# A depthwise convolution split between two engines, conditioning products on four column tiles, and expert products in output halves

### What is the reference?

```python
def conformer_conv(h, w_pw1, b_pw1, w_dw, b_dw, ln_g, ln_b, w_pw2, b_pw2):
    u = h @ w_pw1 + b_pw1                      # 1024 -> 2048
    a, g = jnp.split(u, 2, axis=-1)
    v = a * jax.nn.sigmoid(g)
    v = dwconv(v, w_dw, b_dw)                  # 31 taps, each channel by itself
    v = jax.nn.silu(layernorm(v, ln_g, ln_b))
    return v @ w_pw2 + b_pw2
...
def first_block(...):
    sc, scc = jax.nn.silu(c), jax.nn.silu(c_ctx)
    for i in range(2):
        mod_lat = (sc @ ada_w[i] + ada_b[i])[:, None, :]     # ada_w[i]: 1024 x 6144
        mod_ctx = scc @ ada_w[i] + ada_b[i]
        sh1, sc1, g1, sh2, sc2, g2 = jnp.split(mod_lat, 6, axis=-1)
...
def expert_choice_moe(h, w_router, w_gate, w_up, w_down):    # 16 experts, 1024 x 1024 each
    cap = CAPACITY_FACTOR * S // N_EXPERTS                   # 64 tokens an expert
    aff = jax.nn.softmax((h @ w_router).astype(jnp.float32), axis=-1)
    gates, idx = lax.top_k(aff.swapaxes(1, 2), cap)
    xin = jax.vmap(lambda hb, ib: hb[ib])(h, idx)
    a = jnp.einsum("becd,edf->becf", xin, w_gate)
    b = jnp.einsum("becd,edf->becf", xin, w_up)
    y = jnp.einsum("becf,efd->becd", jax.nn.silu(a) * b, w_down)
    y = y * gates.astype(y.dtype)[..., None]
    out = jax.vmap(lambda ib, yb: jnp.zeros((S, D), yb.dtype).at[ib].add(yb))(
        idx.reshape(B, -1), y.reshape(B, -1, D))
    return out
```

### What was edited?

In `pw1` the last four channel chunks are convolved on TensorE: eight shifted copies of 32 channels are laid on the partitions by DMA (four shifts) and by the free offset (eight steps), VectorE builds diagonal tap matrices, and four column tiles take 32 channels each. VectorE keeps four chunks. The conditioning products run on the same four column tiles, 2048 weight columns of one contraction chunk a round; the second half of the second block's conditioning moves to the stages `qkv` (first loads) and `rope`. The expert products put the two halves of the output on two column tiles, so that nothing is left to be summed; turns become transposes of 128 x 128, the scatter works on halves of 64 rows, and ranks and gates are broadcast by matmuls over the 16 expert rows on TensorE rather than by DMA from memory.

```diff
+PE_CHUNKS = 4
+DVE_CHUNKS = KD - PE_CHUNKS
+SHIFTS, SHIFT = 4, 8
...
-    def multiply(self, pe):
-        prog, PS = self.prog, self.prog.PS
-        pe.nop().then_inc(self.kept, 2)
-        with pe.Fori(0, self.rounds) as i:
-            for b in range(2):
-
-                pe.wait_ge(self.kept, 2 * i + b + 1)
-                for half in range(2):
-                    pe.wait_ge(self.landed[2 * b + half], 16 * i + 16)
-                    for k in range(HALF_K):
-                        last = pe.matmul(PS[0:2, b, 0:512], prog.SC[:, HALF_K * half + k, :],
-                                         self.ring[:, 2 * b + half, k * 512:(k + 1) * 512],
-                                         start=(half == 0 and k == 0), stop=(half == 1 and k == HALF_K - 1))
...
+    def load_first(self, sp):
+        for n in range(ADA_RING):
+            self.load(sp, n)
+
+    def load_rest(self, sp):
+        for n in range(ADA_RING, KD * self.rounds):
+            sp.wait_ge(self.used, n - ADA_RING + 1)
+            self.load(sp, n)
+
+    def multiply_round(self, pe, i):
+        if i >= 1:
+            pe.wait_ge(self.kept, i)
+        for k in range(KD):
+            n = KD * i + k
+            pe.wait_ge(self.landed[n % ADA_RING], 16 * (n // ADA_RING + 1))
+            for j in range(4):
+                last = pe.matmul(self.products[32 * j:32 * j + 32, :], self.prog.SC[:, k, :],
+                                 self.ring[:, n % ADA_RING, j * 512:(j + 1) * 512], start=(k == 0), stop=(k == KD - 1))
+            last.then_inc(self.used, 1)
+        pe.wait_ge(self.kept, i + 1)
+        at = 32 * (self.first + i)
+        turned = self.turned_at[:, at:at + 32].rearrange("p (j c t) -> p c j t", j=4, c=4)
+        for c in range(4):
+            last = pe.matmul(turned[:, c, :, :], self.rows[:, c * P:(c + 1) * P], self.prog.prm("pick", 0, 8),
+                             start=True, stop=True)
+        last.then_inc(self.turned, 1)
+
+    def keep_round(self, act, i):
+        act.wait_ge(self.used, KD * (i + 1))
+        if i >= 1:
+            act.wait_ge(self.turned, i)
+        act.activation(self.rows[:], self.products, ACT.Copy).then_inc(self.kept, 1)
...
-        ada = Ada(prog, 0, 4, reg.take("ADAW", [P, ADA_RING, 4 * 512]), reg.take("ADAR", [2, 2, 512]))
+        ada = Ada(prog, 0, 1, reg.take("ADAW", [P, ADA_RING, 4 * 512]), reg.take("ADAR", [P, 512]))
-        ada = Ada(prog, 4, 2 * ADA_SLICES, ring, tmp.take("ADAR", [2, 2, 512]))
...
+        ada = Ada(prog, 1, 4, ring, rows)
+        PS = prog.PS
+        PE_PSUM = [(PS[:, 3, 0:512], PS[:, 3, 512:768]), (PS[:, 1, 0:512], PS[:, 1, 512:768])]
+        SPANS = ((0, LAT, CLAT), (LAT, TOK, CCTX))
 
         @block.sync
         def _(sp):
-            run_units(sp, g.n, lambda i, s: load_ahead(prog, sp, g, i, s))
+            def shift_chunk(c):
+
+                sp.wait_ge(gated, 2 + DVE_CHUNKS + c + 1)
+                if c >= 2:
+                    sp.wait_ge(convolved, c - 1)
+                for s in range(SHIFTS):
+                    for j in range(4):
+                        sp.dma_start(V4[32 * s:32 * s + 32, c % 2, j, :],
+                                     V[32 * j:32 * j + 32, DVE_CHUNKS + c, SHIFT * s:SHIFT * s + SHIFTED]).then_inc(shifted[c % 2], 16)
+
+            def step(i, s):
+                u = 4 * i + s
+                load_ahead(prog, sp, g, i, s)
+                if isinstance(u, int) and u == g.n - 4:
+                    sp.wait_ge(padded, 3)
+                    shift_chunk(0)
+                if isinstance(u, int) and u == g.n - 2:
+                    shift_chunk(1)
+            run_units(sp, g.n, step)
 
             sp.wait_ge(prog.unit_done, g.base + g.n)
-            ada.load(sp)
+            ada.load_first(sp)
+            shift_chunk(2)
+            for n in range(ADA_RING, KD * ada.rounds):
+                if n == KD + 2:
+                    shift_chunk(3)
+                sp.wait_ge(ada.used, n - ADA_RING + 1)
+                ada.load(sp, n)
...
             taps = Steps(dve, tap_done, CONV_TAPS)
 
-            def round_with_taps(i):
+            def tap_matrix(c):
+                w = prog.prm("w_pe", 32 * c, 32)
+                dve.tensor_tensor(DIAG[c][:].rearrange("p t j c -> p (t j) c"), w.unsqueeze(2).to_broadcast([P, 32, 32]),
+                                  prog.DELTA[:].unsqueeze(1).to_broadcast([P, 32, 32]), ALU.mult).then_inc(diag, 1)
+
+            def round_with_taps(i, last_round=False):
                 taps.round(i - 1)
                 for s in range(4):
                     step(i, s)
-                    for tap in range(8 * s, min(8 * s + 8, CONV_TAPS)):
+                    bounds = (0, 4, 8, 10, CONV_TAPS) if last_round else (0, 8, 16, 24, CONV_TAPS)
+                    if last_round and s == 3:
+                        for c in range(2, PE_CHUNKS):
+                            tap_matrix(c)
+                    for tap in range(bounds[s], bounds[s + 1]):
                         if tap == 0:
                             dve.wait_ge(gated, 2 + 2 * i - 1)
                             dve.wait_ge(padded, 3)
                         conv_tap(prog, dve, taps, i - 1, tap)
             for s in range(4):
                 step(0, s)
+            for c in range(2):
+                tap_matrix(c)
             with dve.Fori(1, EARLY_CHUNKS) as i:
                 round_with_taps(i)
-            round_with_taps(EARLY_CHUNKS)
-
-            late = Steps(dve, late_tap, 2 * CONV_TAPS)
+            round_with_taps(EARLY_CHUNKS, last_round=True)
+
+            many = DVE_CHUNKS - EARLY_CHUNKS
+            late = Steps(dve, late_tap)
             dve.wait_ge(gated, 2 + g.n // 2)
-            with dve.Fori(0, (KD - EARLY_CHUNKS) // 2) as i:
-                late.round(i)
-                for tap in range(CONV_TAPS):
-                    for c in range(2):
-                        conv_tap(prog, dve, late, EARLY_CHUNKS + 2 * i + c, tap, 1)
-            late.round((KD - EARLY_CHUNKS) // 2)
             for tap in range(CONV_TAPS):
-                conv_tap(prog, dve, late, KD - 1, tap)
-            ada.finish(dve, [(0, 2, 6), (1, 0, 6)], [(0, 1), (1, 0), (1, 1)]).wait()
+                for c in range(many):
+                    conv_tap(prog, dve, late, EARLY_CHUNKS + c, tap, many - 1)
+            ada.finish(dve, [(0, 2, 6), (1, 0, 2)], [(0, 1), (1, 0)]).wait()
...
+            def convolve(c):
+
+                pe.wait_ge(diag, c + 1)
+                pe.wait_ge(shifted[c % 2], 16 * 4 * SHIFTS * (c // 2 + 1))
+                if c >= 2:
+                    pe.wait_ge(conv_kept, c - 1)
+                for t in range(SHIFT):
+                    for (a, b, at), ps in zip(SPANS, PE_PSUM[c % 2]):
+                        for j in range(4):
+                            last = pe.matmul(ps[32 * j:32 * j + 32, :], DIAG[c][:, t, j, :],
+                                             V4[:, c % 2, j, at + t:at + t + b - a], start=(t == 0), stop=(t == SHIFT - 1))
+                last.then_inc(convolved, 1)
+
             pe.wait_ge(gated, 2 + g.n // 2)
-            ada.multiply(pe)
+            convolve(0)
+            for i in range(ada.rounds):
+                convolve(i + 1)
+                ada.multiply_round(pe, i)
...
+    ada = prog.late_ada = Ada(prog, 4, ADA_ROUNDS, ring, rows, PS[:, 2, 0:512], PS[:, 3, 512:704],
+                              lambda name: prog.late_sems[name])
...
+        @block.sync
+        def _(sp):
+            ada.load_rest(sp)
+
         @block.tensor
         def _(pe):
             for n, t in enumerate(tiles):
-                if n >= 4:
-                    pe.wait_ge(sined, n - 3)
-                pe.matmul(prog.PS[:, n % 4, 0:LAT], prog.ROT[:], t, start=True, stop=True).then_inc(rotated, 1)
+                if n >= 2:
+                    pe.wait_ge(sined, n - 1)
+                pe.matmul(prog.PS[:, n % 2, 0:LAT], prog.ROT[:], t, start=True, stop=True).then_inc(rotated, 1)
+                if n % 4 == 3:
+                    ada.multiply_round(pe, n // 4)
...
-            sp.wait_ge(slots, 1)
-            sp.dma_start(prog.dram["rows"], ROW[E, :, :]).then_inc(stored, 16)
-            sp.wait_ge(stored, 16)
+            sp.wait_ge(loaded, 32)
...
-        A, B = reg.take("A", [P, D]), reg.take("B", [P, D])
-        YH, YL = reg.take("YH", [P, D], F32R), reg.take("YL", [P, D], F32R)
-        ROWS = reg.take("ROWS", [P, 2, LAT])
+        A, B = reg.take("A", [P, 512]), reg.take("B", [P, 512])
+        YH, YL = reg.take("YH", [P, 512], F32R), reg.take("YL", [P, 512], F32R)
         spare = prog.region(moe.spare, moe.spare_end)
-        HT = spare.take("HT", [P, KD, CAPACITY])
-        SIL = spare.take("SIL", [P, KD, CAPACITY])
-        ST = spare.take("ST", [P, LAT], F32R)
-        prod = spare.take("PROD", [P, LAT])
-        gate = spare.take("GATE", [P, 2])
-        SUM2 = spare.take("SUM2", [P, P])
-        RAW, XS, PS, X = moe.RAW, moe.XS, prog.PS, prog.X
```

(112 more changed lines are left out.)

211 lines of the change are left out of this document (114 added, 97 removed).

### Where does the old version spend its time?

The page is one execution under the profiler, slowest core; times in us unless marked ns, Lnnn a source line. Parts: engine busy times, 40 slices in busy tenths (PEclk is TensorE's granted clock), DMA queues, the critical chain, the costliest instruction groups (busy, mean ns, idle before and its releaser), DMA issues. The chain is left out here.

```text
span 3150.7 us, 37323 instructions
## 1 busy us (share of the span) xinstructions
PE 2790.2 (89%) x14446; PEld 1973.0 (63%) x14446; DVE 1336.6 (42%) x1877; ACT 886.6 (28%) x1319; POOL 48.8 (2%) x59
## 2 busy tenths in 40 slices
PE   7979988989998987888898997968988859999997
PEld 3862277878887866777686875634668645444443
DVE  2699944552354234444463543144333341222223
ACT  3210045331232142443441433223243331111111
POOL 0000000000000002000000000000000000000000
PEclk8989988999999989999899997989989979999998
DMA  5127611211112120001232332100123306999995
GB/s 194 54 94 266 214 47 41 67 57 64 54 60 71 41 72 14 0 1 33 74 104 68 96 99 83 54 16 16 40 65 110 120 9 267 421 420 421 421 420 232
DMA packets 72489, 393.78 MB, mean 125 GB/s; under 512 B 8128, under 2 KB 9792, under 8 KB 41392
## 3 DMA queue, kind: packets, MB, share of 16 engines
q1 hardware_dynamic: 70064, 383.67, 33.3%
q0 software_dynamic: 2304, 8.39, 0.7%
HBM read 389.87 MB, written 2.16 MB: 124 GB/s over the span
## 5 line engine op out<-in xcount | busy, mean ns | idle before, releaser
L267 PE MATMUL PS<-XNH,WHI 128*128 128x512 f32 (+1 forms) x1872 | 583.5, 357 | 41.6 <-DVE WLO L252 14.0
L252 DVE TENSOR_TENSOR WLO<-RAW,WHI 128x1024 fp32r<-128x1024 f32 (+1 forms) x212 | 272.4, 1285 | 814.0 <-ACT WHI L241 814.0
L267 PE MATMUL PS<-XNH,WLO 128*128 128x512 f32 (+1 forms) x1872 | 582.2, 357 | 0.0
L267 PE MATMUL PS<-XNL,WHI 128*128 128x512 f32 (+1 forms) x1872 | 580.6, 356 | 0.0
L241 ACT ACTIVATE WHI<-RAW 128x1024 fp32r<-128x1024 f32 (+1 forms) x212 | 235.0, 1108 | 978.5 <-PE PS L267 955.5
L267 PEld LDWEIGHTS PS<-XNH,WHI 128*128 128x128 f32 x1872 | 321.0, 192 | 98.4 <-DVE WLO L252 24.4
L267 PEld LDWEIGHTS PS<-XNL,WHI 128*128 128x128 f32 x1872 | 320.0, 191 | 50.8
L267 PEld LDWEIGHTS PS<-XNH,WLO 128*128 128x128 f32 x1872 | 319.8, 191 | 50.7
L1983 PE MATMUL PS<-RAWM,XS 128*64 128x512 f32 x1024 | 240.9, 604 | 11.1 <-DMA RAWM<-experts 7.7
L567 DVE SCALAR_TENSOR_TENSOR C<-V,PRM,C (+1 forms) x240 | 241.3, 1046 | 11.8 <-DVE C L567 9.4
L267 PE MATMUL PS<-HH,WHI 128*128 128x512 f32 (+1 forms) x528 | 163.2, 364 | 32.6 <-PEq L810 32.6
(11 more groups left out here) (272 smaller groups left out, 3245.3 us busy)
## 6 DMA issues: line engine op xcount, KB each, us to landing
RAWM<-experts SPq DMA_DIRECT2D x192, 1024.0 KB, 27.9
ADAW<-ada SPq DMA_DIRECT2D x48, 1024.0 KB, 4.9
RAW<-up SPq DMA_DIRECT2D x88, 512.0 KB, 3.6
RAW<-down SPq DMA_DIRECT2D x32, 704.0 KB, 4.1
RAW<-pw SPq DMA_DIRECT2D x24, 512.0 KB, 3.7
ROWS<-rows POOLq DMA_DIRECT2D x16, 512.0 KB, 8.2
RAW<-qkv SPq DMA_DIRECT2D x12, 512.0 KB, 3.6
RAW<-w_in SPq DMA_DIRECT2D x10, 512.0 KB, 3.6
```

Source lines behind the costliest of these rows:

```text
L252: dve.tensor_tensor(prog.WLO[:, at % SPLITS, 0:to.length], prog.RAW[:, at % RAWS, 0:to.length], f32(prog.WHI[:, at % SPLITS, 0:to.length]) ...
L267: last = pe.matmul(prog.PS[:, s, a:b], w, x[:, k, a:b], start=(k == 0 and n == 0), stop=(k == g.k - 1 and n == 2))
```

### How fast was the old version?

| | us |
|---|---|
| median of 3 runs | 3151.05 |
| profiled execution | 3152.55 |
| its span | 3150.7 |
| TensorE (PE) busy | 2790.2 (89%) |
| VectorE (DVE) busy | 1336.6 (42%) |
| ScalarE (ACT) busy | 886.6 (28%) |
| mean granted clock of TensorE | 0.936 |
| moved by DMA | 393.78 MB, mean 125 GB/s |

### What happened to the run time?

Change in run time: -2.5%.

The kernel takes 3073.2 us (median of 4 runs, 3069.3 to 3075.92), against 3150.16 us for the kernel before on the same chip: a ratio of 0.975, 95% interval 0.9734 to 0.9765, 77 us off. The range forecast was 3020 to 3085 us, the likeliest time 3052 us.

A forecast was written before the change was run, and what follows sets the result against it. It took VectorE's taps and TensorE's conditioning to bound the stretch after the last gate, and full DMA the experts. Terms: -87 - 5 + 18 - 20 - 5 = -99 us, about 3052 us, range 3020 to 3085.

The forecast's parts named there:

- Main cause: After the last gate: VectorE keeps 21 + 31 taps, about 57 us; TensorE convolves four chunks, 43 us in all.
- Column tiles: Convolution on TensorE: tiles overlap nearly fully; with four, an estimated 11 us a chunk, 43 us in all.
- strongest way to a slower kernel: Convolution on TensorE: without overlap of four column tiles about 171 us instead of 43, time near 3180 us; slower: 0.03.
- The stretch behind the last gate: Convolution and conditioning chains after the last gate (near 217 us) end after about 85 us instead of 172: 87 us off.
- small copies and a ring of four tiles leave gaps: After the last gate: gaps on top of 60 us for 24 conditioning tiles at 421 GB/s, within the 85 us.
- Before the last gate: Up to the last gate: reordered taps and a shorter first conditioning give 5 us.
- The rotation stage: Rotations wait for twelve more tiles, 30 us of DMA plus gaps, where VectorE's rotation took about 20 us: 18 us added.
- The experts: Among the experts: 16 dropped row broadcasts take 8.4 MB from the full DMA, 20 us; tail after last weight, about 5 us.

### Why was the prediction right about the direction and 21 us too low?

**Main cause, as forecast: four of the eight chunks' taps left VectorE.** With all taps put back on VectorE and everything else of the change kept, the kernel took 3146.65 us, a ratio of 0.9991 (0.998 to 1.0002) to the kernel before: 73 of the 77 us are gone. (The change's other large effects, 27 us gained among the experts and behind them and 30 us lost in the rotation stage, nearly cancel.) In that run TensorE finished the conditioning at 280 us and idled 107 us, until VectorE's last tap ended at 386 us. The other half of this cause is the room on TensorE. Before the change it multiplied conditioning until 388 us, so taps moved onto it would have had to stand behind that work or beside it. With the conditioning's products, in the changed kernel, made as dear as with one column tile (3.43 us for a tile of 1 MB), it took 3135.16 us, 62 us more than the change, 34 us of them behind the last gate and 23 us in the rotation stage. The two gains therefore can't be added: each needs the other.

**Column tiles, right.** The prediction's strongest way to a slower kernel was that four column tiles would not overlap. They did: 0.113 us a pass of 512 columns, a quarter of the 0.446 us of one tile, and 10.5 to 11.1 us a chunk, where 11 us were forecast. "TensorEngine Tiling (Array Packing)" of the Trainium skill, section Theoretical Speedup, has up to 4x where the small dimension is 32 or less (here the stationary operand's 32 columns); the trace agrees, with 0.446 / 0.113 = 3.9x.

**The stretch behind the last gate, mis-sized.** Forecast were 85 us behind the last gated chunk of the first projection in place of 172 us. That gate stood at 230.5 us before the change, not near 217 us, so the old stretch was 162 us; and the new one is 99 us (214.9 to 313.6 us), 14 us more than forecast. The failed term is "small copies and a ring of four tiles leave gaps", which gave the shifted copies no time of their own on the DMA: the 32 copies of the last two chunks, 3.3 MB, are not small for it. From 228 to 236 us copies alone moved 144 GB/s at 60.8% of DMA's share, so by estimate 237 GB/s at a full share, against 421 GB/s for the expert loads. With the convolutions put between the two halves of each conditioning round, so that four tiles load while TensorE convolves, nothing was gained (3078.38 us); nor with the late copies issued from ScalarE's queue (3080.83 us, where the 1 MB loads landed 4.6 us apart beside them in place of 2.5 us), nor with both (3073.85 us). With the convolutions between the half rounds and the late copies left out (TensorE convolves the first two chunks' copies again) the kernel took 3057.6 us, 21 us less than with the copies, and the stretch was 87 us; DMA was in full use for 61 us of it in place of 78 us in the change. Of the 21 us, 16 remain against the kernel with both, in which no load stood behind a late copy. What the change's own order of TensorE would take without the copies wasn't tried, so how much of the 14 us they cost there stays open. "DMA: Bandwidth & Descriptors" of the Trainium skill, section Issuing engines are not separate DMA queues, says that DMAs from several engines run on the same 16 DMA engines, and that another issuer saves only the time to issue; the run with the copies on ScalarE's queue (3080.83 us, no gain) agrees.

**Before the last gate, too small.** 5 us were forecast for the reordered taps and the shorter first conditioning; the first projection starts 5.6 us earlier and its last gate stands 15.6 us earlier, and it stands at 215.9 us with all taps put back on VectorE too. These 10 us too few and the 10 us too many in the old stretch cancel, which is luck. With the stretch behind the gate that makes 79 us in place of the 92 us forecast.

**The rotation stage, mis-sized.** 18 us were added for the half of the second block's conditioning that was moved there; it was 30 us. The forecast counted the loads (12 x 2.5 us) against the rotations as if they ran side by side. They run in turn: VectorE idled 15.9 us for a rotation that stood behind a conditioning round in TensorE's order (31.3 us in three such waits), and DMA, at a share of 0.19 from 1130 to 1140 us, waited for tiles to be used while rotations ran. With the moved half put back behind the convolution the rotations fell to 17.3 us again, the convolution's stretch grew by 44 us, and the kernel took 3084.42 us; so the move itself pays about 11 us, with intervals that just touch. With five rotations put between the halves of each of the two rounds the stage shrank by 8 us in the trace; the kernel took 3068.05 us, with an interval that overlaps the change's.

**The experts, right.** 20 us were forecast from the dropped broadcasts, since DMA was full, and 5 us behind the last weight. The stretch of the expert products shrank by 24 us and the tail by 3 us. With broadcasts of the same size put back among the experts the kernel took 3096.25 us and the stretch 490.7 us, against 492.8 us before the change and 468.6 us in the change, while TensorE was busy only 86 to 87 of 100: the traffic set it, not the turns and scatters.

**The sum.** The forecast overrated the gain up to the end of the convolution by 13 us and underrated the rotation stage's loss by 12 us; each other term agrees within 4 us. That makes 77 us in place of 99 us.

### What carries over to other kernels?

When two engines finish a stage together, moving work from one to the other pays only as far as the other is unburdened in the same change; price both ends. Price small copies by their measured share of the DMA's time and not by their bytes at the loads' rate (here 17 us for 3.3 MB, where 421 GB/s would give 8 us), and add that to the loads that they run beside. Before moving loads into another stage because its DMA is idle, look whether an engine's program order ties that stage's own work to them; here it did, and the move cost that stage 30 us.

### What did the runs show of the hardware that I had not expected?

- Shifted copies of 101 KB, 32 rows of 3.2 KB, moved 144 GB/s at 60.8% of the DMA's share, by estimate 237 GB/s at a full one, 56% of the loads' 421 GB/s. Why they are slower wasn't tested. 16 of them held SyncE's queue for 10.7 to 11.8 us, 0.67 to 0.74 us each.
- VectorE's taps of one chunk alone cost 1.05 us each and some waiting for the tap before; with five chunks interleaved (all taps back on VectorE) one started every 0.96 us (149 in 143.2 us).
- Where TensorE ran only as loads arrived, its granted clock fell: with the late copies on ScalarE's queue it was busy 4.2 and 6.5 of 10 us from 244 to 264 us, at a clock of 0.50 (1.2 GHz). The convolution that began at 261.4 us, behind that stretch, took 11.8 us, against 10.5 us in the change from 284 to 294 us, at a clock of 1.00 (2.4 GHz).
